# Moving the first tap of a gated short convolution from VectorE to ScalarE

### What does this kernel compute?

```python
def causal_short_conv(z, w, bias):          # CONV_K = 3
    width = z.shape[-1]
    y = lax.conv_general_dilated(z, w[:, None, :].astype(z.dtype), window_strides=(1,),
                                 padding=[(CONV_K - 1, 0)],
                                 dimension_numbers=('NWC', 'WIO', 'NWC'),
                                 feature_group_count=width)
    return y + bias.astype(z.dtype)
...
        z = causal_short_conv(cc * ch, conv_w[i], conv_b[i])
        y_conv = (cb * z) @ w_conv_up[i]
        merged = jax.nn.sigmoid(gate_r) * y_ret + jax.nn.sigmoid(gate_c) * y_conv
```

### What does the change do?

The first tap and the bias (one multiply and add over `pbuf[2:]` into `z`) and the two-column copies to and from `conv_end` move from VectorE to ScalarE. A new semaphore `z_begun` tells VectorE that both are done. On ScalarE the new instructions, with the waits that they need, stand after the copy to `sg` and ahead of the weight casts of pass 1 (`after`). Operands and results are the same.

```diff
--- before.py
+++ after.py
@@ -561,6 +561,7 @@
         ret_ready = sem("ret_ready")
         sig_ready = sem("sig_ready")
         merged_done = sem("merged_done")
+        z_begun = sem("z_begun")
         z_ready = sem("z_ready")
         z_hi = sem("z_hi")
         z_used = sem("z_used")
@@ -1342,6 +1343,17 @@
                         act.wait_ge(tile_done, 2 * pair + k + 1)
                         act.wait_ge(merged_done, done + DC + 2 * i + k + 1)
                         act.copy(alike(sg[ps][:, :], ps), cols(main[k], ps)).then_inc(main_drained[k], 1)
+                        j, w, pb = 2 * i + k, WIDTH[ps], pbuf[ps]
+                        bend = [convc[:, bass.ds(j, 1), q:q + 1].rearrange("p a q -> p (a q)") for q in (2, 3)]
+                        s_ch, pair_ch = (3 * k + 1) % 2, base + C_PAIR + 3 * i + (3 * k + 1) // 2
+                        if ps:
+                            act.copy(pb[:, 0:2], row_of(conv_end, j)).then_inc(z_begun, 1)
+                        act.wait_ge(main_drained[s_ch], pair_ch + 2)
+                        if ps == 0:
+                            act.copy(row_of(conv_end, j), pb[:, w:w + 2]).then_inc(z_begun, 1)
+                        act.wait_ge(z_used, DC * ps + j + 1)
+                        act.activation(z[ps][:, :], pb[:, 2:w + 2], ACT.Identity, bias=bend[1], scale=bend[0]) \
+                            .then_inc(z_begun, 1)
                         if ps:
                             for tile in range(3 * k, 3 * k + 3):
                                 after(base + C_PAIR + 3 * i + tile // 2, tile % 2)
@@ -2099,8 +2111,6 @@
                         def c_of(q):
                             return convc[:, bass.ds(j, 1), q:q + 1].rearrange("p a q -> p (a q)")
 
-                        if ps:
-                            steps.then(dve.tensor_copy(pb[:, 0:2], row_of(conv_end, j)))
                         spare(2 * C_PAIR + 6 * i + 3 * k)
                         dve.wait_ge(main_drained[k], pairs[0] + 2)
                         dve.wait_ge(tile_done, 2 * pair_ch + s_ch + 1)
@@ -2108,11 +2118,8 @@
                                           alike(sg[ps][:, :], ps), ALU.mult).then_inc(main_drained[s_ch], 1)
                         dve.wait_ge(main_drained[s_ch], pair_ch + 2)
                         dve.sem_inc(merged_done, 1)
-                        dve.wait_ge(z_used, DC * ps + j + 1)
                         w = WIDTH[ps]
-                        if ps == 0:
-                            steps.then(dve.tensor_copy(row_of(conv_end, j), pb[:, w:w + 2]))
-                        steps.then(dve.tensor_scalar(zs[:, :], pb[:, 2:w + 2], c_of(2), c_of(3), ALU.mult, ALU.add))
+                        dve.wait_ge(z_begun, 2 * (DC * ps + j) + 2)
                         steps.then(dve.scalar_tensor_tensor(zs[:, :], pb[:, 1:w + 1], c_of(1), zs[:, :],
                                                             ALU.mult, ALU.add))
                         steps.then(dve.scalar_tensor_tensor(zs[:, :], pb[:, 0:w], c_of(0), zs[:, :],
@@ -2166,7 +2173,7 @@
                     dve.memset(pbuf[0][:, 0:2], 0.0).then_inc(ones_set, 1)
                     dve.wait_ge(ones_set, 4)
                     with dve.Fori(0, DC // 2) as i:
-                        inside = steps.enter(i, 2 * 4)
+                        inside = steps.enter(i, 2 * 2)
                         conv(i)
                         steps.leave(inside, DC // 2)
                     with dve.Fori(0, DC - 1) as n:
```

### Where does the old version spend its time?

The page is one execution under the profiler, slowest core; times in us unless marked ns, Lnnn a source line. Parts: engine busy times, 40 slices in busy tenths (PEclk is TensorE's granted clock), DMA queues, the critical chain, the costliest instruction groups (busy, mean ns, idle before and its releaser), DMA issues.

```text
span 3509.8 us, 58625 instructions
## 1 busy us (share of the span) xinstructions
PE 3339.8 (95%) x22395; PEld 3275.3 (93%) x22395; DVE 2562.4 (73%) x4312; ACT 1234.0 (35%) x1947; POOL 2231.0 (64%) x1490
## 2 busy tenths in 40 slices
PE   8899999989999989999999998999999999999997
PEld 7899999979899979989999998999999999999986
DVE  5614468768999667998999999742767767766657
ACT  2210131121121232445566665653333332333232
POOL 6588774546677656556666765754666766666545
PEclk9999999999999999999999999999999999999999
DMA  4244432337788769779898988985999989899713
GB/s 160 82 126 121 136 121 74 116 113 240 259 281 281 269 220 315 255 278 349 322 341 327 343 320 296 335 302 182 329 337 335 362 315 344 304 336 336 271 54 102
DMA packets 329279, 876.52 MB, mean 250 GB/s; under 512 B 28672, under 2 KB 122368, under 8 KB 325888
## 3 DMA queue, kind: packets, MB, share of 16 engines
q0 software_dynamic: 119808, 436.26, 34.1%
q1 hardware_dynamic: 92160, 298.66, 25.9%
q10 hardware_dynamic: 117120, 139.09, 11.7%
HBM read 785.69 MB, written 88.21 MB: 249 GB/s over the span
## 4 chain that ended last, share of the span: by engine, by line
PE 56%; DVE 26%; DMA 7%; POOL 5%; issue 3%; ACT 3%; ACTq 0%; DVEq 0%; SPq 0%; POOLq 0%
PE main L834 38%; PE main L1139 12%; DVE rows L1935 5%; DMA rows<-v_rows,s_idx 5%; DVE scr L1942 4%; POOL v_lo L788 2%; DVE hot L2234 2%; PE scr L1071 2%; POOL rows L741 2%; ACT v_hi L1535 1%; PE scr L939 1%; PE main L1180 1%; DVE eq L1883 1%; POOL w_lo L705 1%; DMA raw<-stream 1%
## 5 line engine op out<-in xcount | busy, mean ns | idle before, releaser
L705 POOL TENSOR_TENSOR w_lo<-raw,w_hi 128x1024 fp32r<-128x1024 f32 x206 | 522.4, 2536 | 279.4 <-ACT w_hi L1232 275.0
L834 PE MATMUL main<-mix_hi,w_hi 128*128 128x304 f32 (+2 forms) x2808 | 668.3, 312 | 26.2 <-POOL w_lo L705 17.2
L1942 DVE SCALAR_TENSOR_TENSOR scr<-rows,s_dot,scr 128x1024 f32<-128x1024 f32 x412 | 529.1, 1284 | 213.9 <-DMA rows<-v_rows,s_idx 183.4
L834 PE MATMUL main<-mix_lo,w_hi 128*128 128x304 f32 (+2 forms) x2808 | 655.6, 308 | 0.0
L834 PE MATMUL main<-mix_hi,w_lo 128*128 128x304 f32 (+2 forms) x2808 | 655.1, 308 | 0.0
L741 POOL DMA_INDIRECT rows<-u_rows,s_idx x384 | 398.0, 1036 | 224.7 <-DVE s_dot L1935 140.3
L1935 DVE CUSTOM_DVE_ANT_0 rows<-rows,scr 128x1024 f32<-128x1024 f32 x396 | 461.3, 1214 | 62.1 <-PE main L834 40.0
L834 PEld LDWEIGHTS main<-mix_hi,w_hi 128*128 128x128 f32 x2808 | 469.1, 190 | 32.7 <-POOL w_lo L705 20.7
L1139 PE MATMUL main<-h_hi,v_hi 128*128 128x304 f32 x2048 | 465.5, 309 | 34.9 <-DVE res L2353 22.8
L834 PE MATMUL main<-a_hi,w_hi 128*128 128x320 f32 (+1 forms) x1728 | 467.9, 325 | 31.1 <-POOL w_lo L705 16.4
L741 POOL DMA_INDIRECT rows<-v_rows,s_idx x384 | 368.6, 960 | 173.1 <-issue 74.7
(11 more groups left out here) (284 smaller groups left out, 5165.0 us busy)
## 6 DMA issues: line engine op xcount, KB each, us to landing
raw<-stream SPq DMA_DIRECT2D x480, 512.0 KB, 4.2
gate_d<-gbuf ACTq DMA_DIRECT2D x19, 2048.0 KB, 9.8
act_d<-actb ACTq DMA_DIRECT2D x120, 304.0 KB, 6.1
gate_in<-gate_d ACTq DMA_DIRECT2D x30, 1216.0 KB, 13.4
h<-act_d SPq DMA_DIRECT2D x120, 304.0 KB, 7.5
rows<-u_rows,s_idx POOLq DMA_INDIRECT x384, 6.0
rows<-v_rows,s_idx POOLq DMA_INDIRECT x384, 7.8
score_d<-stage ACTq DMA_DIRECT2D x16, 320.0 KB, 4.1
```

Of the source, the lines that this page charges most:

```text
L705: pool.tensor_tensor(w_lo[:, s, :], raw[:, s, :], w_hi[:, s, :].bitcast(F32), ALU.subtract) \
L834: last = pe.matmul(main[s][:, dst:dst + n], wt[:, s, c * P:(c + 1) * P], rows[:, c, src:src + n], start=(c == 0 and wt is w_hi and rows is ...
L1942: dve.scalar_tensor_tensor(acc[:, :], got[:, :], s_dot[:, t * P + n:t * P + n + 1], acc[:, :], ALU.mult, ALU.add).then_inc(dot_done, 1)
```

### What were the times without the change?

| | |
|---|---|
| median time | 3508.0 us |
| lowest and highest of 3 | 3507.51 and 3512.03 us |
| time of the profiled execution | 3512.03 us, its span 3509.8 us |
| TensorE matmuls, busy share of the span | 95% |
| VectorE | 73% |
| GpSimd | 64% |
| ScalarE | 35% |
| chain that ended last | TensorE 56%, VectorE 26%, DMA 7%, GpSimd 5%, ScalarE 3% |

### What did the forecast say?

The prediction took TensorE to bound pass 1's convolution stage (busy 173.75 of 180.00 us) and summed serial chain 45, slow clock 13 and absorbed waits minus 8 to 50 us more: 3558 us, range 3540 to 3576.

### Did it help?

Run time went up by 1.6%.

The changed kernel takes 3568.8 us (median of 4 runs, 3562.69 to 3577.39), against 3510.02 us before (4 runs, 3507.51 to 3519.18): a ratio of 1.0165, interval 1.0136 to 1.0194, slower by 58.8 us. The profiled execution, which is none of these four, took 3558.33 us, its span 3556.5 us; the one before had 3512.03 and 3509.8 us.

A forecast was written before the change was run, and what follows sets the result against it.

The forecast's parts named there:

- The serial chain, 5.6 us per channel: Pass 1's convolution stage: TensorE sits out product, scaling, high cast, low half and hand-overs; 45 us over eight channels.
- The clock behind each idle, 1.6 us: Pass 1's convolution stage: TensorE runs at half speed after each gap, about 1.6 us more per gap, 13 us.
- What would vanish, 8 us: Pass 1's convolution stage: present 6 us of TensorE waits and 1.6 us of slow clock probably absorbed, minus 8.
- Pass 0, nothing: First pass's convolution stage: TensorE never short of work, weight casts on GpSimd, so no effect counted.
- The strongest way to the other side, 3500 us: Pass 1: casts' lateness hidden, 17.6 us off VectorE removes waits and slow stretch; 3500 us; chance of faster 0.03.

### Why was the prediction right on the direction and the size, and which terms were off?

**Main cause, shown.** The change put ScalarE's wait for VectorE's product ahead of the weight cast that feeds TensorE's next tile. ScalarE works in the order of its program, so a cast that was free after the channel's first tile could not start before the second tile had ended and its product was made. In each of eight channels of pass 1 TensorE then sat out product, scaling, high cast and low half: 50.5 us in eight idles. With that one cast put back ahead of the wait, and everything else of the change kept, the kernel took 3505.65 us against 3509.72 us before. With only the wait put into the kernel before, and no work moved, it took 3554.47 us. So the order costs all of the 58.8 us: 44.8 for a wait in that place alone, and the other 14 with the scaling in the serial chain too. The traces put these 14 down to idle (50.5 us in place of 40.6) and to slower matmuls (185.11 us busy in place of 179.22); no run separates the scaling's own time in them. The same work behind the cast costs nothing. The Trainium skill, page "TensorE: Matmul & The Clock Gate" (section "Architectural detail: the array is 16× 32×32, not 1× 128×128"), says that ScalarE's and VectorE's queues are strict first-in, first-out; the timeline agrees: ScalarE waits 7.41 us for the product, until 929.09 us, while the cast behind it needs nothing of that wait.

**The serial chain, 5.6 us per channel: right in kind, 0.7 us too short.** The forecast was that TensorE sits out product, scaling, high cast, low half and the hand-overs between them. It measured 6.3 us, and nearly all of the difference lies in the low half on GpSimd: it took 3.03 or 3.04 us in that place in all eight channels, where the forecast had its mean in the kernel before, 2.41. The product took the forecast 0.82 us (0.84) and the high cast its 1.05 (1.04). The scaling ran for 0.92 us where 0.73 had been taken from a cast of the same shape, but the cast behind it started 0.83 us after it; the hand-overs came to some 0.5 us in place of 0.6. In the old stage the low half ran beside other work of VectorE; now one of VectorE's taps began 0.05 or 0.06 us before each of these low halves. That this is what slows it was not tested by a run of its own.

**The clock behind each idle, 1.6 us: 2.2 us.** The stage's matmuls took 16.3 us longer in all (185.11 against 168.84 us busy), and the stage before held one slow stretch of its own that had cost 1.6; together 17.9 us, 2.2 us per idle. The forecast had taken for every gap what it read behind a single 3.17 us idle of the kernel before, where the clock was at 0.50 for 3.2 us. Behind the eight idles of 6.3 us it stayed there for 3.0 to 6.2 us, read in stretches of 0.5 us.

**What would vanish, 8 us: close.** The forecast subtracted 6 us of waits and the 1.6 us of slow clock behind one of them. TensorE had waited 7.7 us in the stage before (6.0 for low halves, 1.7 for a merged row) and none of these waits is left, so with the slow clock it was 9.3 us.

**The sum.** As measured 50.5 + 17.9 - 9.3 = 59.1 us, against a stage that grew by 59.8 and a forecast of 45 + 13 - 8 = 50. The forecast of 3558 us lay 11 us under the median of 3568.8: 9 us because the first two terms were too small by 5.5 and 4.9 and the third by 1.3, and 2 us because the kernel before, taken at 3508.0, came out at 3510.02.

**Pass 0, nothing: right.** GpSimd makes both weight parts there, so no cast stands behind the scaling; TensorE is busy for 101.5 of 102 us in both kernels.

**The strongest way to the other side, 3500 us.** It held that the lateness of the casts is hidden and that VectorE's lighter load brings the waits down. The first half is false for the kernel as changed. The second is nearly what the kernel does once the cast is ahead: its stage took 172.3 us where 175.8 were needed before, and the whole kernel 4.1 us less (the interval of the ratio, 0.9968 to 0.9992, leaves 3 to 11 us), where some 7.7 us of waits and 1.6 us of slow clock were to win. With 17.8 us less busy time on VectorE (140.05 against 157.83) it could not bring much more, since TensorE was busy for 168.84 of those 175.8 us.

**Where the profile and the median differ.** The profiled execution's span grew by 46.7 us, the medians by 58.8. The stage alone grew by 59.8 in that profile; the stretches before and behind it, in which only pass 0's convolution was changed, came out 13 us shorter. They hold the same matmuls, with 5.6, 5.4 and 3.8 us less busy time in the three largest of them (831.97 against 837.54 us ahead of the stage, 1318.12 against 1323.48 and 886.62 against 890.37 behind it), which fits a slightly higher granted clock in that one execution (0.99 against 0.98 in the second, 0.98 against 0.97 in the third; 0.98 in both in the first). That execution was also the fastest of the five of the changed kernel, 10 us under the median of the other four. That the change has no part in those 13 us is likely by this, but not shown.

### What carries over to other kernels?

Before work is moved to an idle engine, look at what else that engine does in its program's order: a wait that the new work needs also holds back everything written behind it, and here that was the cast that feeds the busiest engine. ScalarE was 35% busy, and its idle time said nothing about that. Put what feeds the bottleneck first and the wait last; the same work then costs nothing, and the gain is bounded by the bottleneck's own idle time in that stage (here 7.7 us of waits, and the 1.6 us of slow clock behind one of them), not by the busy time taken from the other engine.

### What did the runs show of the hardware?

- An idle of TensorE costs more than its length, and not the same each time. Behind the eight idles of 6.3 us the clock stayed at half speed (1.2 GHz in place of 2.4) for 3.0 to 6.2 us, in one channel for a whole stretch of 6.00 us at 0.50. With a wait for the end of the second tile alone ahead of the cast there were four idles of 3.56 us: one was followed by 0.50 at once, two by a fall about a microsecond later, and one by 1.00. In the run with one cast back ahead of the wait an idle of 2.50 us was followed by 1.00 and one of 2.11 us by 0.60 over 3.5 us, and in the kernel before one of 2.67 us by 0.55 and then 0.50. The Trainium skill, page "TensorE: Matmul & The Clock Gate" (section "What's actually happening"), says that the number of matmuls run at half clock after a kernel's start differs between runs of one kernel. No run here looks at the start; within one trace the stretches behind equal idles differ as told, and the four runs with that shorter wait spread over 19.4 us, with mean clocks from 0.974 (slowest) to 0.980 (fastest).
- VectorE's scaling of 128x640 took 0.61 us in three channels of the kernel before and 2.84 to 3.36 us in five. In all five a low half of GpSimd started 0.08 to 0.57 us behind it, and it ended 0.36 us after that low half; beside the other three none ran. With nothing but the wait for the product added it took 0.61 us in all eight channels, and there the last tap, which fell beside the low half, took 2.85 us in all eight, where the tap ahead of it took 0.88. The same scaling on ScalarE took 0.92 us in every channel. Two channels, the first of the kernel before, the second with the wait alone:

```profile
927.75 3.36 DVE L2115 TENSOR_SCALAR z<-pbuf,convc 128x640 f32<-128x640 f32 x1
928.32 2.43 POOL L705 TENSOR_TENSOR w_lo<-raw,w_hi 128x1024 fp32r<-128x1024 f32 x1
```
```profile
934.93 2.73 POOL L705 TENSOR_TENSOR w_lo<-raw,w_hi 128x1024 fp32r<-128x1024 f32 x1 [7.05 <-ACT w_hi L1232]
935.49 2.85 DVE L2120 SCALAR_TENSOR_TENSOR z<-pbuf,convc,z 128x640 f32<-128x640 f32 x1
```

- The Trainium skill, page "SBUF — State Buffer" (section "🔬 SBUF: two separate sides"), says that VectorE and GpSimd share a pair of ports, and that of two instructions that need it the one which starts first holds it to its end while the other waits. The trace agrees that the two engines hold each other up, but not always that the first keeps the pair: by their starts the five long scalings were first, and were held up all the same, while in the changed kernel a tap begun 0.06 us before the low half took its usual 0.89 us and the low half 3.03. No run here separated the ports from another cause. As an estimate, about 5 of the 17.6 us that left VectorE (8 x 0.61) were work, and the rest was waiting beside the low half.
